# Second layer norms cut into parts, hidden values rounded on ScalarE, first norms on a 10-slab grid

**Trace summary.** How to read it: one execution, slowest core, us unless ns; L and a number is a source line. 1 busy time by engine, 2 the same in 40 slices (tenths; PEclk the granted TensorE clock), 3 DMA queues, 4 the chain that set the end, 5 groups by cost and what they waited for, 6 DMA issues and landing times.

```text
span 2451.7 us, 33696 instructions
## 1 busy us (share of the span) xinstructions
PE 2370.7 (97%) x12923; PEld 2272.8 (93%) x12923; DVE 1367.1 (56%) x2056; ACT 985.8 (40%) x1629; POOL 1274.6 (52%) x680
## 2 busy tenths in 40 slices
PE   8999999999999898999999999999999999999987
PEld 7999999999999787999998999999999989999987
DVE  4455564545756572656368766663156786664134
ACT  3335454545545433445333433333233434333223
POOL 4455554455554344455464555565465646555543
PEclk9999999999999999999999999999999999999999
DMA  5444434344366757445543322226543323225443
GB/s 198 148 113 134 146 110 142 97 124 128 105 200 210 231 173 234 151 159 169 213 137 107 111 75 83 75 93 221 205 145 122 127 72 99 83 68 209 153 150 115
DMA packets 147492, 345.31 MB, mean 141 GB/s; under 512 B 14366, under 2 KB 93302, under 8 KB 145142
## 3 DMA queue, kind: packets, MB, share of 16 engines
q1 hardware_dynamic: 147334, 343.17, 43.4%
HBM read 290.30 MB, written 53.84 MB: 140 GB/s over the span
## 4 chain that ended last, share of the span: by engine, by line
PE 86%; DVE 7%; DMA 3%; issue 2%; ACT 1%; SPq 1%; ACTq 0%; DVEq 0%
PE acc L275 9%; PE acc L277 9%; PE acc L276 9%; PE acc L2095 8%; PE acc L2096 8%; PE acc L2099 8%; PE kd L2095 4%; PE fb L2095 4%; PE fb L2096 4%; PE kd L2096 4%; PE kd L2099 4%; PE fb L2099 4%; DVE total L1158 1%; PE fb L627 1%; PE w L617 1%
## 5 line engine op out<-in xcount | busy, mean ns | idle before, releaser
L262 POOL TENSOR_TENSOR wlo<-raw,whi 128x1024 fp32r<-128x1024 f32 x150 | 371.0, 2476 | 469.3 <-ACT whi L256 469.1
L275 PE MATMUL acc<-xh,whi 128*128 128x416 f32 x1200 | 432.6, 360 | 0.7 <-DVE grow L871 0.7
L277 PE MATMUL acc<-xh,wlo 128*128 128x416 f32 x1200 | 424.9, 354 | 0.0
L276 PE MATMUL acc<-xl,whi 128*128 128x416 f32 x1200 | 421.9, 352 | 0.0
L1926 POOL TENSOR_TENSOR l_wlo<-l_raw,blocks_hi 128x512 fp32r<-128x512 f32 x176 | 234.9, 1346 | 262.2 <-DVE l_raw L2208 154.9
L256 ACT ACTIVATE whi<-raw 128x1024 fp32r<-128x1024 f32 x150 | 158.6, 1057 | 403.9 <-PE acc L277 306.4
L275 PEld LDWEIGHTS acc<-xh,whi 128*128 128x128 f32 x1200 | 227.2, 189 | 9.4 <-issue 7.4
L276 PEld LDWEIGHTS acc<-xl,whi 128*128 128x128 f32 x1200 | 227.2, 189 | 3.0 <-issue 0.2
L277 PEld LDWEIGHTS acc<-xh,wlo 128*128 128x128 f32 x1200 | 226.9, 189 | 2.8
L2095 PE MATMUL acc<-low_r,blocks_hi 128*128 128x416 f32 x608 | 217.3, 357 | 4.9 <-DVE temps L2226 3.5
L1926 POOL TENSOR_TENSOR sums_r<-sums,blocks_hi 128x512 fp32r<-128x512 f32 x132 | 185.1, 1419 | 56.0 <-ACT blocks_hi L1988 36.5
(11 more groups left out here) (514 smaller groups left out, 5782.8 us busy)
## 6 DMA issues: line engine op xcount, KB each, us to landing
l_raw<-in_wB SPq DMA_DIRECT2D x132, 512.0 KB, 3.5
raw<-in_wA SPq DMA_DIRECT2D x110, 512.0 KB, 3.5
half_R<-in_w SPq DMA_DIRECT2D x52, 704.0 KB, 4.2
raw<-in_wB SPq DMA_DIRECT2D x40, 512.0 KB, 4.1
half_S<-in_w SPq DMA_DIRECT2D x25, 704.0 KB, 4.3
xraw<-in_xT SPq DMA_DIRECT2D x32, 416.0 KB, 5.3
hb<-temps SPq DMA_DIRECT2D x44, 208.0 KB, 1.9
stage<-in_xT SPq DMA_DIRECT2D x40, 208.0 KB, 4.0
```

Source lines behind the costliest of these rows:

```text
L262: self.nc.gpsimd.tensor_tensor(self.wlo[:, n % 4], self.raw[:, n % 4], self.whi[:, n % 3].bitcast(F32), ALU.subtract).then_inc(self.lo_don ...
L275: pe.matmul(bank[:, 0:TG], hi[:, a], self.xh[x][:, a], start=(a == 0), stop=False)
L276: pe.matmul(bank[:, 0:TG], hi[:, a], self.xl[x][:, a], start=False, stop=False)
L277: last = pe.matmul(bank[:, 0:TG], lo[:, a], self.xh[x][:, a], start=False, stop=(a == KD - 1))
```

**Old kernel.**

| | before |
|---|---|
| median of 3 runs | 2458.7 us (2455.66 to 2460.02) |
| profiled execution | 2453.55 us, span 2451.7 us |
| TensorE busy | 2370.7 us (97%) |
| VectorE / ScalarE / GpSimd busy | 1367.1 / 985.8 / 1274.6 us (56% / 40% / 52%) |
| first pair, 1287 to 1645 us: TensorE, VectorE busy | 352.3 and 248.1 of 358 us |
| second pair, 1847 to 2208 us: TensorE, VectorE busy | 348.5 and 265.2 of 361 us |
| one product of a pair; one slab; one half slab on TensorE (spacing in the chain of waits) | 2.29; 4.51; 6.24 us |

**Computes.**

```python
def layer_norm(x, g, b):
    mu = jnp.mean(x, -1, keepdims=True)
    var = jnp.mean(jnp.square(x - mu), -1, keepdims=True)
    return (x - mu) * lax.rsqrt(var + 1e-5) * g + b

x = layer_norm(ALPHA * x + mix @ w_out, ln1_g, ln1_b)          # first norm
gate, up = jnp.split(x @ w_ffn_in, 2, axis=-1)                 # 1024 -> 2 x 2816
h = jax.nn.silu(gate) * up
x = layer_norm(ALPHA * x + h @ w_ffn_out, ln2_g, ln2_b)        # second norm
```

**Patch.** Norms 5 and 6 become 25 parts, two in each hidden tile's seven products, behind P5 and P1; each of the two pairs has one such norm. Norms 7 and 8 both run in the last half slabs, five half slabs to a norm, and their loads start together. ScalarE writes the rounded high part of a hidden tile where VectorE did. The first norms begin every 10 slabs, and their mean is taken behind slab 2 of the ten instead of slab 1.

```diff
+    def reduce(self, x, part, of, signal):
+        ts = slice(TG // of * part, TG // of * (part + 1))
+        ins = self.nc.vector.tensor_reduce(self.total[:, ts], self.over_tiles(x[:, :, ts]), AX.X, ALU.add)
+        if part == of - 1:
+            ins.then_inc(signal, 1)
...
+    def sum_squares(self, dve, n, sq, part=0, of=1):
+        dve.wait_ge(self.squared, n + 1)
+        self.reduce(sq, part, of, self.sq_summed)
...
+    def with_all(self, x, stat, op, part, of, signal):
+        ks = slice(KD // of * part, KD // of * (part + 1))
+        ins = self.nc.vector.tensor_tensor(x[:, ks], x[:, ks], self.every_tile(stat, KD // of), op)
+        if part == of - 1:
+            ins.then_inc(signal, 1)
...
+    def invert(self, dve, n, part=0, of=1):
+        ts = slice(TG // of * part, TG // of * (part + 1))
         dve.wait_ge(self.root_done, n + 1)
-        self.nc.vector.reciprocal(self.var, self.root[:]).then_inc(self.rstd_done, 1)
+        ins = self.nc.vector.reciprocal(self.var[:, ts], self.root[:, ts])
+        if part == of - 1:
+            ins.then_inc(self.rstd_done, 1)
...
-    SUM, MEAN, CENTRE, SQUARE, SUM_SQ, VARIANCE, ROOT, SCALE, GAIN, STORE = 0, 1, 2, 3, 4, 6, 6, 7, 8, 10
+    SUM, MEAN, CENTRE, SQUARE, SUM_SQ, VARIANCE, ROOT, SCALE, GAIN, STORE = 0, 2, 2, 3, 4, 6, 6, 7, 8, 10
...
+        return 1 + (n - 1) // 10 if 1 <= n <= 40 else None, (n - 1) % 10
...
+    LATE = {17: (7, "sum"), 18: (7, "mean"), 19: (7, "sum_sq"), 20: (7, "variance"), 21: (7, "scale"), 22: (8, "sum"), 23: (8, "mean"),
+            24: (8, "sum_sq"), 25: (8, "variance"), 26: (8, "scale")}
+    PARTS = [(name, i, of) for name, of in (("sum", 4), ("mean", 1), ("centre", 2), ("square", 2), ("sum_sq", 4), ("variance", 1), ("invert", 2),
+                                            ("scale", 4), ("gain", 4), ("store", 1)) for i in range(of)]
+    def pair_norm(j, name):
+        if name == "P5" and j >= 1:
+            return 2 * (j - 1)
+        return 2 * (j - 2) + 1 if name == "P1" and j >= 2 else None
...
-        6: (high[:, 14:22], low(56, 64), 1, 1, 15), 7: (high[:, 14:22], low(56, 64), 1, 2, 16),
-        8: (high[:, 0:8], high[:, 8:16], 1, 3, 18),
+        6: (high[:, 14:22], low(56, 64), 1, 1, 15),
+        7: (high[:, 0:8], high[:, 8:16], 1, 2, 18), 8: (low(64, 72), low(55, 63), 1, 3, 18),
...
+                    load_norm(7)
                     load_norm(8)
                     sp.dma_start(last_x, io["x1"][LAST]).then_inc(S["x_in"], 16)
-                if norm_step(r, i, True)[1] == STORE:
-                    store_norm(8)
+                if r == 2 and i in (23, 28):
+                    store_norm(7 if i == 23 else 8)
...
-                if n == 34 and r == 2:
-                    sp.wait_ge(y_out, 32)
-                    load_norm(7)
...
+        def round_hidden(r, j):
+            act.wait_ge(combines, combined(r, j, "HA"))
+            if j == KF - KD:
+                act.wait_ge(y_out, 16 * r)
+            nc.scalar.activation(h_hi(AREAS[r][0], j, j + 1)[:, 0], u2, ACT.Copy).then_inc(copies, 1)
...
+                if name == "P4":
+                    round_hidden(r, j)
                 if name == "P1":
                     copy_m1(r, j)
...
+        def late_norms(i):
+            k, at = LATE.get(i, (None, None))
+            if k is None:
+                return
+            x, sq, which, _, _ = NORM[k]
+            if at == "mean":
+                norm.square(act, k, sq, x)
+            if at == "variance":
+                norm.take_root(act, k)
+            if at == "scale":
+                norm.gain(act, k, x, which, 0, KD)
...
                 dve.wait_ge(combines, combined(r, j, "HA"))
+                dve.wait_ge(copies, copied(r, j, "HH"))
                 hh = h_hi(area, j, j + 1)[:, 0]
-                signal(nc.vector.tensor_copy(hh, u2))
-                dve.wait_ge(combines, combined(r, j, "HH"))
                 signal(nc.vector.tensor_tensor(h_lo(area, j, j + 1)[:, 0], u2, hh.bitcast(F32), ALU.subtract))
...
+            if name == "sum":
+                dve.wait_ge(S["x_in"], 16 * there)
+                norm.sum(x, part, of)
+            if name == "centre":
+                norm.centre(dve, k, x, part, of)
+            if name == "sum_sq":
+                norm.sum_squares(dve, k, sq, part, of)
+            if name == "invert":
+                norm.invert(dve, k, part, of)
+            if name == "scale":
+                norm.scale(dve, k, x, part, of)
...
```

More of the change, by code:

```diff
@@ L1153, in every_tile, with sum, centre, scale @@
         return a.unsqueeze(1).broadcast_to([P, k, TG])
-    def sum(self, x):
-        self.nc.vector.tensor_reduce(self.total[:], self.over_tiles(x), AX.X, ALU.add).then_inc(self.summed, 1)
-    def centre(self, dve, n, x):
-        dve.wait_ge(self.mean_full, n + 1)
[L1162 to L1168, removed]
+    def reduce(self, x, part, of, signal):
[3 more added lines that the diff above has]
+            ins.then_inc(signal, 1)
+    def sum(self, x, part=0, of=1):
+        self.reduce(x, part, of, self.summed)
+    def sum_squares(self, dve, n, sq, part=0, of=1):
[6 more added lines that the diff above has]
+            ins.then_inc(signal, 1)
+    def centre(self, dve, n, x, part=0, of=1):
+        dve.wait_ge(self.mean_full, n + 1)
+        self.with_all(x, self.mean, ALU.subtract, part, of, self.centred)
+    def invert(self, dve, n, part=0, of=1):
+        ts = slice(TG // of * part, TG // of * (part + 1))
         dve.wait_ge(self.root_done, n + 1)
-        self.nc.vector.reciprocal(self.var, self.root[:]).then_inc(self.rstd_done, 1)
+        ins = self.nc.vector.reciprocal(self.var[:, ts], self.root[:, ts])
+        if part == of - 1:
+            ins.then_inc(self.rstd_done, 1)
+    def scale(self, dve, n, x, part=0, of=1):
         dve.wait_ge(self.rstd_done, n + 1)
-        self.nc.vector.tensor_tensor(x, x, self.every_tile(self.var), ALU.mult).then_inc(self.scaled, 1)
+        self.with_all(x, self.var, ALU.mult, part, of, self.scaled)
     def take_mean(self, pe, n):
@@ L1182, in take_variance, with square @@
         pe.matmul(self.var, self.keep["mean_of"][:], self.total[:], start=True, stop=True).then_inc(self.var_full, 1)
-    def square(self, act, n, sq, x):
+    def square(self, act, n, sq, x, part=0, of=1):
         act.wait_ge(self.centred, n + 1)
-        self.nc.scalar.activation(sq, x, ACT.Square).then_inc(self.squared, 1)
+        ks = slice(KD // of * part, KD // of * (part + 1))
+        ins = self.nc.scalar.activation(sq[:, ks], x[:, ks], ACT.Square)
+        if part == of - 1:
+            ins.then_inc(self.squared, 1)
     def take_root(self, act, n):
@@ L1531, in vector @@
             if n == norm_at["scale"]:
+                norm.invert(dve, 0)
                 norm.scale(dve, 0, nxt[:])
@@ L1596, in copied @@
     if name == "M1":
-        return (r - 1) * 3 * KF + (3 * j if j else 1)
-    return (r - 1) * 3 * KF + 3 * j + {"GATE_A": 2, "GATE_B": 3 if j == KF - 1 else 4}[name]
-COMBINED = ("U2", "U4", "GATE_A", "UP_B", "U3", "UP_A", "HA", "HH", "HL", "GATE_B", "HB")
+        return (r - 1) * 4 * KF + (4 * j if j else 1)
+    return (r - 1) * 4 * KF + 4 * j + {"GATE_A": 2, "HH": 3, "GATE_B": 4 if j == KF - 1 else 5}[name]
+COMBINED = ("U2", "U4", "GATE_A", "UP_B", "U3", "UP_A", "HA", "HL", "GATE_B", "HB")
 def combined(r, j, name):
@@ L1727, in layer, with norm_step, pair_part @@
             count((r, "half", i), RAW_SIGNAL[half_place(r, i)[0]])
[L1729 to L1742, removed]
+    def norm_step(n):
+        return 1 + (n - 1) // 10 if 1 <= n <= 40 else None, (n - 1) % 10
[7 more added lines that the diff above has]
+        return 2 * (j - 2) + 1 if name == "P1" and j >= 2 else None
+    def pair_part(j, name):
+        at = pair_norm(j, name)
+        return PARTS[at] if at is not None and at < len(PARTS) else (None, None, None)
     NORM = {
@@ L1842, in halves @@
                             sp.wait_ge(hb_out, 16 * KF * r)
-                        else:
-                            store_norm(4)
                     load_residual(r, i // 2)
@@ L1873, in sync @@
             for k in (3, 4):
-                if n == 11 * (k - 1) - 4:
+                if n == 10 * (k - 1) - 3:
                     sp.wait_ge(x1_out, 16 * (k - 1))
                     load_norm(k)
-            k, at = norm_step(0, n)
-            if at == STORE:
-                store_norm(k)
+            if n > 1 and n % 10 == 1:
+                store_norm(n // 10)
             if n == IN - 3:
@@ L1906, in sync @@
                     load_half(r, 3)
-                if n == 4:
+                if n == 3:
                     sp.wait_ge(stage_out, 16 * staged(r, 0))
                     load_norm(5 if r == 1 else 6)
-                if n == 34 and r == 2:
-                    sp.wait_ge(y_out, 32)
-                    load_norm(7)
-                k, at = norm_step(r, n)
-                if at == STORE:
-                    store_norm(k)
```

(65 more changed lines are left out.)

**Predicted.** The prediction took TensorE to bound the kernel, so only its waits count. Pairs 18 us plus slabs 11, less 7 in the last half slabs, gave 22 us less: 2437 us, 8 times in 10 between 2429 and 2448 us.

**After the run.** New time over old: 0.9869, so faster.

The changed kernel takes 2425.68 us (median of 4 runs, 2424.69 to 2427.2) against 2458.15 us before, a ratio of 0.9869 (95% interval 0.9852 to 0.9886): 32.5 us or 1.3% faster.

A forecast was written before the change was run, and what follows sets the result against it.

The forecast's parts named there:

- the first norms' earlier grid: Beside the slabs: norm 1's shorter wait, 3.4 us of sums and 3.2 us at the first half slab go, 11 us gained.
- The feared loss: In the pairs: ScalarE's new wait makes rounded blocks 0.8 us late in 44 tiles, 35 us lost; slower had chance 0.04.
- the prediction's first sentence: Whole kernel: TensorE, busy 97%, bounds it; in the pairs it idles only where VectorE, with a 6.2 us reduction queued, is late.
- the pairs' term: In both pairs: reductions cut and norm 7 taken out give back waits for sums, variances, banks and rounded blocks, about 18 us.
- the forecast gain of 22 us: Whole kernel: 18 us from the pairs plus 11 beside the slabs, less 7 in the last half slabs.
- Norm 1's wait: Beside the slabs: its mean comes one slab of 4.5 us later, and its 12.9 us wait shrinks by that.
- the second late mean: Beside the slabs: the remaining 3.4 us of waiting for sums there goes.
- the late first half slab: At the first half slab: the 3.2 us delay by norm 4's gain goes, since norm 4 ends four slabs earlier.
- the move of norm 7 to the end: In the last half slabs: a third load and little slack between two norms' steps cost 7 us more.
- The two norms' tighter steps: In the last half slabs: five half slabs each leave little slack between sum, mean, square and variance, 2 us more.
- the load's term: In the last half slabs: a third load before norm 7's sum adds some 5 us to the 6.6 us wait.

**Why the prediction was right in kind and too small.**

**The main cause.** Most of the gain came from TensorE's waits in the two pairs' products, made by VectorE's long norm instructions. Cutting them, putting one part behind each P5 and P1 and moving norm 7 out removed every such wait: the pairs went from 362.3 and 374.4 us to 353.7 and 356.5 us. With norms 5 and 6 put back uncut at their old, close steps, and all else kept, the kernel took 2445.2 us instead of 2425.7 us, so this alone is 19.5 us of the 32.5 us. It does not hang on who rounds the hidden tiles: with VectorE rounding, the first pair took 362.3 us with the norm uncut and 353.7 us with it cut. The other large part is the first norms' earlier grid: with that alone put back the kernel took 14.3 us more.

**What bounds the kernel: right, with a misread row.** The prediction held that only what makes TensorE wait counts, not the other engines' own savings, and that is so. Putting the rounding copy back on VectorE raised its busy time in a pair from 220.5 to 248.5 us and left the kernel at 2425.9 us. The feared loss, ScalarE late with rounded blocks in each of 44 tiles, did not come: TensorE waits for no rounded block in the pairs after. But the prediction's first sentence put every wait in the pairs down to a 6.2 us reduction in VectorE's queue. The late banks, 6.7 of the 18.2 us, had a reciprocal and a scaling ahead of their release (start, us):

```profile
1347.58 2.75 DVE L1170 RECIPROCAL w<-root 128x416 f32<-128x416 f32 x1
1350.37 3.62 DVE L1172 TENSOR_TENSOR low<-low,w 128x3328 f32<-128x3328 f32 x1
...
1354.52 0.59 DVE L2226 TENSOR_TENSOR temps<-temps,acc 128x416 f32<-128x416 f32 x1
```

The change cut these too. And 3.1 us, in six of the fifteen waits, were for blocks that ScalarE rounds.

**The step that failed: the size of the pairs' term.** The prediction added up the waits that the profile lists in the pairs, 18 us, and took that for their cost. The pairs' products gave back 26.5 us (8.6 and 17.9), and these 8.5 us are most of the 10.5 by which the forecast gain of 22 us fell short: the list holds only TensorE's idle time, not the time in which it runs slower between and behind the waits. TensorE's timeline before, at the five waits of the first pair (start, us, idle before in brackets), then at norm 6's late bank and three waits of norm 7 in the second pair:

```profile
1312.89 0.96 PE L1178 MATMUL w<-total,mean_of 128*128 128x416 f32 x2 [1.68 <-DVE total L1158]
...
1332.52 0.43 PE L2095 MATMUL acc<-low_r,blocks_hi 128*128 128x416 f32 x1 [0.38 <-ACT blocks_hi L1988]
...
1338.48 0.96 PE L1182 MATMUL w<-total,mean_of 128*128 128x416 f32 x2 [1.17 <-DVE total L1166]
1340.17 0.57 PE L2095 MATMUL fb<-low_r,blocks_hi 128*128 128x416 f32 x1 [0.72 <-ACT blocks_hi L1988]
1342.97 1.26 PE L2099 MATMUL fb<-low_r,sums_r 128*128 128x416 f32 x4
...
1355.16 0.46 PE L2095 MATMUL acc<-low_r,blocks_hi 128*128 128x416 f32 x1 [1.77 <-DVE temps L2226]
...
1918.21 0.46 PE L2095 MATMUL acc<-low_r,blocks_hi 128*128 128x416 f32 x1 [1.73 <-DVE temps L2226]
...
2007.99 0.97 PE L1182 MATMUL w<-total,mean_of 128*128 128x416 f32 x2 [1.12 <-DVE total L1166]
2009.68 0.43 PE L2095 MATMUL acc<-low_r,blocks_hi 128*128 128x416 f32 x1 [0.72 <-ACT blocks_hi L1988]
...
2024.67 0.46 PE L2095 MATMUL kd<-low_r,blocks_hi 128*128 128x416 f32 x1 [3.22 <-DVE temps L2226]
```

The first pair's brackets add up to 5.7 us, but that stretch lost 8.6. Behind the two waits of 1.17 and 0.72 us the same kind of four matmuls took 1.26 us that takes 0.93 us elsewhere, and the granted clock before shows why (window; length; PE busy; granted clock; DMA share, GB/s):

```profile
1340.00:1344.00 4.00, 3.83 (x12) 0.57 0.00 0
...
1902.00:1907.00 5.00, 4.27 (x14) 0.66 0.01 2
...
2009.00:2013.00 4.00, 3.32 (x17) 1.00 0.00 0
```

The first two windows, behind the late variance of norms 5 and 6, were in part at the lower of the clock's two levels, 1.2 GHz instead of 2.4. The third lies behind the same two waits of norm 7 (1.12 and 0.72 us), and there the clock stayed full. The product around the two waits took 4.6 and 4.5 us more than the usual 2.29 in norms 5 and 6, and 3.1 us more in norm 7, so work at the lowered clock took about 1.5 us each time. It was no cost on top of VectorE's: from the variance's matmul to the first matmul behind the late bank 16.7 us passed for all three norms (1338.48 to 1355.16, 1901.54 to 1918.21, 2007.99 to 2024.67). The bank came when VectorE's queue had come to it; where the clock was low TensorE waited 1.77 and 1.73 us for it, where it was full 3.22 us. Slow work stood there in the place of a wait, and the list of waits leaves it out. The Trainium skill (TensorE: Matmul & The Clock Gate, section "A second HAM failure mode: psum-queue depth-cycling") tells of a kernel whose short idles between groups of matmuls kept lowering the clock, which cost it throughput. The trace agrees that the clock fell behind short waits, at two of these three places, but not that the fall itself cost time here. After the change the granted clock is 1.00 over both pairs.

The rest is two things. Restarts, that is, time lost when TensorE starts again behind a wait: the product around the wait of 1.77 us took 1.99 us more than the usual 2.29, so a wait costs some 0.2 us beyond its bracket, and the pairs had fifteen of them, 3 to 3.5 us. And the two small products of norm 7, 0.7 us each, left the second pair. Together 18.2 listed, some 3 of work at the lowered clock, 3 to 3.5 of restarts and 1.4 of moved products make about 26 us, against 26.5 measured.

**The slabs: the sum came out, with two terms too large and one left out.** For the first norms' earlier grid the forecast was 11 us; the stretch gave 11.7 us. Norm 1's wait shrank by 3.3 us rather than 4.5, the second late mean (3.4 us) went, and the late first half slab fell from 3.2 to 0.7 us rather than to nothing. That is 9.2 us of listed waits; the rest is again restarts and work at a lowered clock, which the forecast left out (the granted clock was 0.57 from 1091 to 1095 us, behind the second late mean before). That the sum fits is in part luck. With the first norms put back at 11 slabs the kernel took 14.3 us more, and its slabs 2.5 us more than in the kernel before, with the same waits but the clock lowered for longer behind the second late mean (0.55 from 1091 to 1098 us) and also in the first half slab (0.57 from 1186 to 1190 us, against 1.00 before). So the same change of grid was worth 11.7 us in one pair of traces and 14.2 in the other.

**The last half slabs: right in sum, not in each term.** For the move of norm 7 to the end the forecast was 7 us more; the end took 7.7. The third load made the wait longer by 3.5 us (10.15 less 6.64), not 5. The two norms' tighter steps show as waits of 0.69, 0.72 and 0.53 us, 1.9 together against an estimate of 2. The two small products of norm 7, 1.4 us, now stand there, and the forecast had left them out; that they and the new restarts fill what the load's term had too much is luck. The move still paid while norms were uncut: with norm 7 put back into the second pair as well, that pair lost 11.9 us and the end won 8.0, and the kernel was 3.8 us slower. What it would be worth with the norms cut was not tried.

**What stays open.** The medians differ by 32.5 us, the traces by 28.2. Of the 4.3 us between them, 2.9 are the unchanged work ahead of the second slab, which took 961.4 us in the trace before and 964.3 in the one after. The kernel before also scatters with its clock: of 18 more executions of it, the six with a mean granted clock of 0.985 to 0.987 took 2451.9 to 2457.8 us, the twelve at 0.983 or 0.984 took 2457.3 to 2466.5 us, and the profiled one (0.986, 2453.55 us) is like the first six. Where in the others the clock fell is in no trace.

**What to carry to other kernels.**

When a second job shares an engine that frees the buffers of the bounding engine, cut its instructions to the slack of one step and put them where that engine has nothing to free; check the distance from each part to the one that needs it, since one whole reduction (6.2 us) two products (4.6 us) ahead of its reader cost a wait of 2.3 us even where the parts were spread. Size such a gain from the length of the stretch against its undisturbed pace, not from the list of waits: what TensorE loses at restarts and at a lowered clock is not in that list, and here 18.2 us of listed waits were worth 26.5. Relieving an engine that nobody waits for gains nothing: with the norms cut, 28 us of VectorE's time in a pair bought 0.

**What the runs showed of the hardware that was not expected.**

A lowered clock followed some short waits and not others like them. In the kernel before, waits of 1.17 and 0.72 us within 3 us were followed by a granted clock of 0.57 over 4 us, and 1.06 and 0.73 us by 0.66 over 5 us; but 1.12 and 0.72 us, at the same steps of norm 7, were followed by 1.00 (2009 to 2013 us). With only the first norms' grid changed, the same two waits of norm 7 (1.13 and 0.73 us) were followed by 0.66 from 2001 to 2006 us. Single waits of 1.77 us (1.00 from 1354 to 1358 us) and 3.22 us (1.00 from 2024 to 2030 us) left the clock full; one of 2.26 us, in the run with the norms uncut but spread, did not (0.58 over 4 us). So the length of a wait alone did not tell whether the clock fell, and two traces of the same waits can differ by it.

A rounding copy on ScalarE seems not to be free where VectorE is crowded: with uncut norms at close steps the pairs took 364.6 and 377.5 us with it and 362.3 and 374.3 us without, in one trace each, while with cut norms both ways took 353.7 and 356.5 us. The medians with uncut norms differ by 2.9 us, which is not clear of the noise.

The reduction over eight tiles (128x3328) took 6.2 us on VectorE, a subtraction of as many elements 3.6 us; a quarter of the reduction took 1.72 us (1.55 was forecast), so the four quarters cost 0.7 us more than the whole. The Trainium skill (VectorE: DVE Perf Modes, section "Rules for kernel authors") calls such a reduction the slowest operation of this engine and advises to restructure it on a hot path. The trace agrees that it is slower than the subtraction, and here cutting and spreading it was enough; but the reciprocal of 128x416 took 2.75 us, more than three times as long for each element read as the reduction.
